# Expert retrieval: a tile's routing in two halves of four heads, and gathers that wait for their own half

## The chip, the cores and the metric

One core of one Trainium2 chip runs the whole program. The metric is device microseconds of one execution, the median of three runs: 9719.1 us (9714.61 to 9739.89).

## The reference, cut to what matters

The program is one inference step of a two-layer backbone. Each layer ends with an expert retrieval (PEER) over 5 tiles of 128 tokens, 128 context and 512 latent tokens. Only this part is touched:

```python
qh = (xb @ wq).reshape(t, 8, 2, 128)                       # 8 heads, 2 halves of the key
s = jnp.einsum('thpd,hpnd->thpn', qh, keys)                # 128 keys each
sv, si = lax.top_k(s, 16)                                  # 16 lists of 16 a token
cand = (sv[:, :, 0, :, None] + sv[:, :, 1, None, :]).reshape(t, 8, 256)
cidx = (si[:, :, 0, :, None] * 128 + si[:, :, 1, None, :]).reshape(t, 8, 256)
best, pos = lax.top_k(cand, 16)
e = jnp.take_along_axis(cidx, pos, -1)                     # 8 * 16 = 128 experts a token
g = jax.nn.softmax(best, -1)
act = jax.nn.gelu(jnp.einsum('thkd,td->thk', u_tab[e], xb))
return jnp.einsum('thk,thkd->td', g * act, v_tab[e])       # rows of 1024 floats
```

## The kernel before

`expert_stage` runs once a layer, over 5 tiles of 128 tokens (one token a partition) with 128 picks each. A pick is two gathers of POOL: an indirect DMA (L588) that brings a row of 1024 floats for each of the 128 tokens, 512 KB, from `peer_u` for the dot product and later one from `peer_v` for the weighted sum. That makes 640 + 640 gathers a layer.

All engines walk the same hand-written order, `expert_turns`, and each picks out what is its own. Turn n runs dot n (VectorE, L739: row times hidden vector, summed into one column of `hid`). LAG = 67 turns later, in turn n + 67, comes sum n: ScalarE builds a diagonal matrix of the weight (L655) and PE multiplies it with the row into `acc` (L621). Four diagonals are held. After every 64 dots VectorE and ScalarE make the GELU ("cube"), and two turns before the sums that need them the weights ("weights"). At the end of a tile come "mean" and "norm", and the 32 even ones among the last 64 sums are VectorE's (L765, L768).

Gathered rows stand in `row`, 16 slots that are used in turn, in the order of dots and sums in `expert_turns`. A gather waits until the slot's last user is done: a dot, or a sum. In turns 0 to 66 a turn has one gather, from turn 67 on two (dot n, then sum n - 67). The first gather of a tile waits for the tile's indices (semaphore `idx`).

The routing of a tile is VectorE's: a generator `route(i)` in 33 portions, one for each "route" entry of the order. Portions 0 to 15 are the 16 lists of 16 best keys (`top16`, L667 to L671, on 128 scores each); portion 16 adds the candidates of all 8 heads (L679, 128x2048); portions 17 to 24 are the best 16 of 256 candidates of each head; portion 25 makes a few small instructions (L687 to L694), whose result `best` goes to ScalarE's exponential (L644, order entry of BEST_PORTION); portions 26 to 31 turn the position into the two key numbers by a comparison with an iota, a product and a sum, each over 128x2048 (L699, L702, L704), twice; portion 32 writes the indices (L709) and the softmax (L711 to L713).

Tile 0's routing stands ahead of the first dot, whole. "scores 1" (PE and ScalarE: the key scores of tile 1) follows it. Tile i + 1's routing stands in tile i, one portion in every third turn: turns k = 4, 7, ... 100 of the tile.

Of the kernel before, what the change touches and what calls it, by code (L numbers as in the profile page):

```python
# [11 lines left out]
ALU = mybir.AluOpType  # L12
ACT = mybir.ActivationFunctionType
AX = mybir.AxisListType

P = 128
# [14 lines left out]
HEADS, NKEYS, TOPK = 8, 128, 16  # L31
HALF = 128
PICKS = HEADS * TOPK
# [388 lines left out]
DIAGS = 4  # L422
HALF_PICKS = PICKS // 2
LAG = HALF_PICKS + 3
PORTIONS = 33
BEST_PORTION = 25


def expert_turns():


    yield "scores", 0
    yield "hidden", 0
    for p in range(PORTIONS):
        yield "route", (0, p)
    yield "scores", 1
    for n in range(TILES * PICKS + LAG):
        i, k = n // PICKS, n % PICKS
        if i < TILES:
            yield "dot", n  # L440
        if k % HALF_PICKS == HALF_PICKS - 1 and i < TILES:
            yield "cube", n // HALF_PICKS
        if n >= LAG - 2 and (n - LAG + 2) % HALF_PICKS == 0 and n < TILES * PICKS + HALF_PICKS:
            yield "weights", (n - LAG + 2) // HALF_PICKS
        if n >= LAG:
# [12 lines left out]
    yield "mean", TILES - 1  # L458
    yield "norm", TILES - 1
# [7 lines left out]
def expert_stage(nc, e, l, s_rows):  # L467
# [3 lines left out]
    HP, LOW = 2 * HEADS, -3.0e38  # L471
# [10 lines left out]
    with Stage(nc, "expert") as st:  # L482
        row = st.sb("row", [P, SLOTS, D])
        x, h, junk = st.sb("x", [P, 2, D]), st.sb("h", [P, 2, D]), st.sb("junk", [P, 2, D])
# [18 lines left out]
        flat = lambda ap: ap.rearrange("p a b -> p (a b)")  # L503
        tile_of = lambda n: n // PICKS
        half = lambda j: slice(j % 2 * HALF_PICKS, (j % 2 + 1) * HALF_PICKS)
        N_CONST = 6

        def arrived(eng, kind, n):
# [5 lines left out]
        def summed(eng, count):  # L514

            eng.wait_ge(s.sum, done_by["pe"][count])
            if done_by["dve"][count]:
                eng.wait_ge(s.add, done_by["dve"][count])

        with nc.Block() as block:  # L520
# [106 lines left out]
            def _(act):  # L627
                act.wait_ge(s.const, 16 * N_CONST)
                for kind, n in expert_turns():
                    if kind == "scores":  # L630
# [5 lines left out]
                        for b in range(4):  # L636
                            act.wait_ge(s.mm, 4 * n + b + 1)
                            if b == 0 and n:
                                act.wait_ge(s.best, n)
# [21 lines left out]
            @block.vector  # L661
            def _(dve):
                step = Chain(dve, s.dve)
                wide16 = [P, HEADS, TOPK, TOPK]

                def top16(vals, rest, v16, i16):
                    step(dve.max(v16[:, 0:8], vals))  # L667
                    step(dve.max_index(i16[:, 0:8], v16[:, 0:8], vals))  # L668
# [2 lines left out]
                    step(dve.max_index(i16[:, 8:16], v16[:, 8:16], rest))  # L671

                def route(i):
                    for b in range(HP):
                        dve.wait_ge(s.sc, 4 * i + b // 4 + 1)
                        top16(sc[:, b, :], left[:], sv[:, b, :], si[:, b, :])
                        yield
                    svh = sv[:].rearrange("p (h s) k -> p h s k", s=2)
                    step(dve.tensor_tensor(cand[:], svh[:, :, 0, :].unsqueeze(3).to_broadcast(wide16),  # L679
                                           svh[:, :, 1, :].unsqueeze(2).to_broadcast(wide16), ALU.add))  # L680
                    yield
                    if i:
                        dve.wait_ge(s.exp, i)
                    for n in range(HEADS):
                        top16(flat(cand[:, n]), cleft[:], best[:, n, :], pos[:, n, :])
                        yield
                    step(dve.tensor_copy(tot[:, 0, :], best[:, :, 0]))  # L687
                    dve.tensor_tensor(best[:], best[:], tot[:, 0, :].unsqueeze(2).to_broadcast([P, HEADS, TOPK]),
                                      ALU.subtract).then_inc(s.best, 1)
                    posf = flat(pos[:])  # L690
                    step(dve.tensor_single_scalar(part[:, 0, :], posf, 4, ALU.logical_shift_right))
                    step(dve.tensor_single_scalar(part[:, 1, :], posf, 15, ALU.bitwise_and))
                    step(dve.tensor_copy(partf[:], part[:]))
                    step(dve.tensor_copy(sif[:], si[:]))  # L694
                    yield
                    sih = sif[:].rearrange("p (h s) k -> p h s k", s=2)
                    hv = hot[:].rearrange("p (h k) c -> p h k c", h=HEADS)
# [8 lines left out]
                    step(dve.tensor_scalar(ids[:, 2, :], ids[:, 0, :], float(NKEYS), base[:, 0:1], ALU.mult, ALU.add))  # L706
# [3 lines left out]
                    dve.wait_ge(s.exp, i + 1)  # L710
                    step(dve.tensor_reduce(tot[:, 0, :], ex[:, i % 2], AX.X, ALU.add))  # L711
                    step(dve.reciprocal(tot[:, 1, :], tot[:, 0, :]))
                    dve.tensor_tensor(ex[:, i % 2], ex[:, i % 2],  # L713
                                      tot[:, 1, :].unsqueeze(2).to_broadcast([P, HEADS, TOPK]), ALU.mult)\
                       .then_inc(s.g, 1)
                    yield

# [2 lines left out]
                for kind, n in expert_turns():  # L720
                    if kind == "route":
                        next(routes[n[0]])
                        if n[1] == PORTIONS - 1:
                            assert next(routes[n[0]], None) is None
                    elif kind == "hidden":
                        dve.wait_ge(s.x, 16 * (n + 1))
# [19 lines left out]
                        dve.tensor_tensor(c, c, a, ALU.mult).then_inc(s.cub, 1)  # L746
                    elif kind == "weights":
                        i = n // 2
                        dve.wait_ge(s.g, i + 1)
# [2051 lines left out]
```

## Time and profile before

| what | value |
|---|---|
| median of three runs | 9719.1 us |
| the profiled execution, its own time | 9733.38 us |
| its span, first to last instruction | 9731.6 us |
| PE, VectorE (DVE), ScalarE (ACT), GpSimd (POOL) busy | 7168.3, 5011.9, 1743.6, 3808.6 us |
| gathers (L588) | 2560, in two stages of 1280 |
| POOL busy in them | 2809 us (1421.7 + 1387.4) |
| dots (L739) | 1280, 1560.5 us |
| bytes of the gathers' queue | 1342.34 MB of 1936.00 MB |

Times are from the span's start. The expert stage of layer 0 gathers from about 3050 to 4835 us, that of layer 1 from about 7891 to 9696 us; in the page's 40 slices these are the ones where POOL is busy for 7 tenths and the DMA engines for 9. POOL's issue of a gather counts as busy, the transfer behind it is the DMA engines'. "A <- B" in a row of waits is idle time of A that ended when B was done; "issue" is time in which the engine waited for nothing that the profile shows.

### The profile page before, as it was taken

How to read it: one execution, taken by the hardware profiler on the slowest of the kernel's cores; microseconds unless marked ns; L12 is line 12 of the kernel's file. 1: busy time of each engine (PE TensorE's matmuls, PEld its weight loads, DVE VectorE, ACT ScalarE, POOL GpSimd, SP SyncE). 2: the span in 40 equal slices, each digit the busy share in tenths (PEclk: the TensorE clock that was granted, in tenths of full speed). 3: DMA queues.
4: the chain of work that ended last, by engine and by line, in shares of the span. 5: the costliest groups of instructions: out<-in, count | busy, mean ns of one | idle time of the engine just before them, and what ended most of it. 6: DMA issues, size and time to landing. Idle time of an engine off the chain costs nothing. (4 is left out here: it accounts for less than half of the span.)

```text
span 9731.6 us, 86153 instructions
## 1 busy us (share of the span) xinstructions
PE 7168.3 (74%) x32042; PEld 4736.7 (49%) x32042; DVE 5011.9 (52%) x7685; ACT 1743.6 (18%) x3270; POOL 3808.6 (39%) x2854
## 2 busy tenths in 40 slices
PE   5989568799761677777669885687987617777676
PEld 2877458799341222222238764587983402222222
DVE  3322757432547666665433226564325475666654
ACT  0012234222100111111100122342222001111111
POOL 0310512100213777777613104121002147777776
PEclk8989779888885999999989897798888859999999
DMA  4322430100425999999943224201014169999999
GB/s 167 117 97 84 164 130 36 44 32 20 177 74 195 368 380 379 380 374 407 358 165 114 95 96 173 102 36 44 32 45 161 71 221 367 372 378 378 369 398 360
DMA packets 637344, 1936.00 MB, mean 199 GB/s; under 512 B 70997, under 2 KB 142037, under 8 KB 632409
## 3 DMA queue, kind: packets, MB, share of 16 engines
q0 software_dynamic: 368640, 1342.34, 36.1%
q1 hardware_dynamic: 268298, 588.32, 16.8%
q8 instruction: 246, 4.03, 0.2%
q14 instruction: 160, 1.31, 0.0%
HBM read 1794.55 MB, written 142.19 MB: 199 GB/s over the span
## 5 line engine op out<-in xcount | busy, mean ns | idle before, releaser
L621 PE MATMUL expert_acc<-expert_row,expert_diag 128*128 128x512 f32 x4864 | 2404.8, 622 | 1181.7 <-DMA expert_row<-in_peer_v,expert_idx 769.6
L739 DVE CUSTOM_DVE_ANT_0 expert_junk<-expert_row,expert_h 128x1024 f32<-128x1024 f32 x1280 | 1560.5, 1226 | 1233.3 <-DMA expert_row<-in_peer_u,expert_idx 1196.2
L621 PEld LDWEIGHTS expert_acc<-expert_row,expert_diag 128*128 128x128 f32 x4864 | 852.3, 193 | 2729.1 <-issue 1388.0
L588 POOL DMA_INDIRECT expert_row<-in_peer_u,expert_idx x1280 | 1421.7, 1111 | 661.7 <-issue 389.6
L588 POOL DMA_INDIRECT expert_row<-in_peer_v,expert_idx x1280 | 1387.4, 1084 | 390.3 <-issue 275.6
L655 ACT ACTIVATE expert_diag<-expert_ident,expert_wt 128x128 f32<-128x128 f32 x1216 | 472.7, 399 | 2381.6 <-PE expert_acc L621 2303.1
L337 POOL TENSOR_TENSOR proj_wl<-proj_w,proj_wh 128x4096 fp32r<-128x4096 f32 (+1 forms) x40 | 354.8, 8870 | 1351.3 <-DVE proj_wh L385 1351.3
L1089 PE MATMUL mcols_ps<-mcols_w,hidden_hT 128*128 128x256 f32 x2560 | 619.3, 397 | 124.6 <-ACT mcols_o L1098 103.6
L314 PE MATMUL proj_ps<-proj_wl,proj_hT 128*128 128x512 f32 (+1 forms) x1600 | 629.7, 394 | 97.3 <-POOL proj_wl L337 97.3
L314 PE MATMUL proj_ps<-proj_wh,proj_hT 128*128 128x512 f32 (+1 forms) x1600 | 629.1, 393 | 0.0
L314 PE MATMUL proj_ps<-proj_wh,proj_hTl 128*128 128x512 f32 (+1 forms) x1600 | 628.6, 393 | 0.0
L1089 PEld LDWEIGHTS mcols_ps<-mcols_w,hidden_hT 128*128 128x128 f32 x2560 | 500.4, 200 | 229.8 <-ACT mcols_o L1098 119.5
L1930 POOL TENSOR_TENSOR scan_kl<-scan_hkT,scan_ex 128x1024 f32<-128x1024 f32 x70 | 176.9, 2528 | 936.8 <-ACT scan_ex L1895 936.8
L314 PEld LDWEIGHTS proj_ps<-proj_wl,proj_hT 128*128 128x128 f32 x1600 | 303.3, 190 | 167.6 <-issue 98.8
L2585 POOL TENSOR_TENSOR rw_kd<-rw_x,rw_dec 128x1024 f32<-128x1024 f32 x10 | 23.5, 2351 | 834.1 <-ACT rw_emid L2531 834.1
L327 ACT COPY proj_o<-proj_ps 128x512 f32<-128x512 f32 (+1 forms) x120 | 69.6, 580 | 1539.1 <-PE proj_ps L314 1539.1
L314 PEld LDWEIGHTS proj_ps<-proj_wh,proj_hT 128*128 128x128 f32 x1600 | 303.3, 190 | 69.0
L314 PEld LDWEIGHTS proj_ps<-proj_wh,proj_hTl 128*128 128x128 f32 x1600 | 303.1, 189 | 68.8
L327 DVE COPY proj_o<-proj_ps 128x512 f32<-128x512 f32 (+1 forms) x80 | 54.6, 683 | 541.8 <-PE proj_ps L314 541.8
L1415 POOL TENSOR_TENSOR gprep_xs<-gprep_xs,gprep_cw 128x1536 f32<-128x1536 f32 x10 | 37.3, 3734 | 740.1 <-DMA gprep_rope<-in_rope 733.6
L918 PE MATMUL merge_ps<-merge_wb,merge_yT 128*128 128x512 f32 x640 | 301.9, 635 | 25.4 <-DVE merge_mix L1027 18.7
L381 DVE SCALAR_TENSOR_TENSOR proj_dist<-proj_w 128x2048 f32<-128x2048 f32 (+1 forms) x80 | 214.3, 2678 | 161.5 <-PE proj_ps L314 158.9
(453 smaller groups left out, 10836.2 us busy)
## 6 DMA issues: line engine op xcount, KB each, us to landing
proj_w<-in_w_in SPq DMA_DIRECT2D x30, 2048.0 KB, 9.8
mod_w<-in_w_mod SPq DMA_DIRECT2D x24, 2048.0 KB, 7.7
mcols_w<-in_w_in SPq DMA_DIRECT2D x32, 1024.0 KB, 6.7
scratch_PR<-proj_o SPq DMA_DIRECT2D x30, 1024.0 KB, 5.3
rprep_xs<-scratch_PR SPq DMA_DIRECT2D x30, 928.0 KB, 12.7
gprep_xs<-scratch_PR SPq DMA_DIRECT2D x30, 768.0 KB, 8.5
scratch_RQ<-rprep_res SPq DMA_DIRECT2D x10, 2304.0 KB, 7.9
rw_x<-scratch_RQ SPq DMA_DIRECT2D x40, 512.0 KB, 6.9
```

What stands on the lines that cost most here:

```text
L314: mm = pe.matmul(ps[:, m, 0:width], ours[:, k, m * P:(m + 1) * P], theirs[:, b, k, 0:width], start=(k == 0 and n_product == 0), stop=(k == ...
L327: copy(o[:, b, m, 0:width], ps[:, m, 0:width]).then_inc(s, 1)
L337: pool.tensor_tensor(w_low[:, b, :, cols], w[:, b, :, cols], w_high[:, b, :, cols], ALU.subtract).then_inc(s_low, 1)
L381: dve.scalar_tensor_tensor(out=dist[:, :, cols], in0=w[:, b, blocks, cols], scalar=4097.0, in1=w[:, b, blocks, cols], op0=ALU.mult, op1=AL ...
L588: pool.indirect_dma_start(out=slot(kind, n), out_offset=None, in_=e.peer_u if kind == "dot" else e.peer_v, in_offset=bass.IndirectOffsetOn ...
L621: mm = pe.matmul(acc[:, i % 2, c, :], diag[:, done % DIAGS, :], slot("sum", n)[:, c * CHUNK:(c + 1) * CHUNK], start=(k == 0), stop=(k == P ...
L655: act.activation(diag[:, done % DIAGS, :], ident[:], ACT.Copy, scale=wt[:, k:k + 1])\
L739: dve.tensor_tensor_reduce(junk[:, n % 2], slot("dot", n), h[:, i % 2], 1.0, 0.0, ALU.mult, ALU.add, hid[:, k:k + 1]).then_inc(s.dot, 1)
L918: mm = pe.matmul(ps[:, n_mm % 4, :], lhs, rhs, start=(c == 0), stop=(c == depth - 1))
L1089: mm = pe.matmul(self.ps[:, 0:self.W], self.hT[:, k, m * P:(m + 1) * P], self.w[:, c % 2, k, :], start=(k == 0), stop=(k == KD - 1))
L1415: step(pool.tensor_tensor(xs[:, 1, :], xs[:, 1, :], cw[:, 1, :], ALU.mult))
L1930: pool.tensor_tensor(kl[:, v % 2], hkT[:], ex[:, v % 2], ALU.mult).then_inc(h.kl, 1)
```

## The change

The 33 portions become 2 x 17, one set for heads 0 to 3 and one for heads 4 to 7: 8 key lists, the candidates of 4 heads, 4 candidate lists, the small instructions, twice the three one-hot instructions (now in one portion, over 64 picks), and the indices and softmax of 64 picks. POOL waits for indices at every 64th dot, for its own half. Semaphores `best`, `exp`, `idx` and `g` count halves. Of tile 0 the first 17 portions stand ahead of the first dot, the others one each behind dots 0 to 16; "scores 1" follows in turn 17. Tile 1 is routed at every second turn, k = 22 to 88 of tile 0; later tiles at every third, k = 4 to 103. The wait for old sums before the indices are overwritten counts the same half of two tiles before.

```diff
-PORTIONS = 33
-BEST_PORTION = 25
+PORTIONS = 17
+BEST_PORTION = 13
...
-    yield "scores", 1
     for n in range(TILES * PICKS + LAG):
         i, k = n // PICKS, n % PICKS
         if i < TILES:
             yield "dot", n
+        if n < PORTIONS:
+            yield "route", (0, PORTIONS + n)
+        if n == PORTIONS:
+            yield "scores", 1
...
-            if k % 3 == 1 and 1 <= k // 3 <= PORTIONS:
-                yield "route", (i + 1, k // 3 - 1)
+            p = (k - 22) // 2 if i == 0 else (k - 4) // 3
+            if 0 <= p < 2 * PORTIONS and k == ((22 + 2 * p) if i == 0 else (4 + 3 * p)):
+                yield "route", (i + 1, p)
...
-                    if kind == "dot" and n % PICKS == 0:
-                        pool.wait_ge(s.idx, tile_of(n) + 1)
+                    if kind == "dot" and n % HALF_PICKS == 0:
+                        pool.wait_ge(s.idx, n // HALF_PICKS + 1)
...
-                    elif kind == "route" and n[1] == BEST_PORTION:
-                        i = n[0]
-                        act.wait_ge(s.best, i + 1)
-                        act.activation(ex[:, i % 2], best[:], ACT.Exp).then_inc(s.exp, 1)
+                    elif kind == "route" and n[1] % PORTIONS == BEST_PORTION:
+                        i, part_no = n[0], n[1] // PORTIONS
+                        act.wait_ge(s.best, 2 * i + part_no + 1)
+                        act.activation(ex[:, i % 2, of_part(part_no)], best[:, of_part(part_no)], ACT.Exp)\
+                           .then_inc(s.exp, 1)
...
                 def route(i):
-                    for b in range(HP):
+                    for h in range(2):
+                        yield from route_part(i, h, of_part(h), half(h))
+
+                def route_part(i, h, hs, ks):
+                    wide4 = [P, HEADS // 2, TOPK, TOPK]
+                    for b in range(HEADS * h, HEADS * (h + 1)):
                         dve.wait_ge(s.sc, 4 * i + b // 4 + 1)
                         top16(sc[:, b, :], left[:], sv[:, b, :], si[:, b, :])
                         yield
...
                     for k in range(2):
-                        step(dve.tensor_tensor(hot[:], partf[:, k, :].unsqueeze(2).to_broadcast([P, PICKS, TOPK]),
-                                               iota[:].unsqueeze(1).to_broadcast([P, PICKS, TOPK]), ALU.is_equal))
+                        step(dve.tensor_tensor(hot[:, ks],
+                                               partf[:, k, ks].unsqueeze(2).to_broadcast([P, HALF_PICKS, TOPK]),
+                                               iota[:].unsqueeze(1).to_broadcast([P, HALF_PICKS, TOPK]), ALU.is_equal))
+                        step(dve.tensor_tensor(hv, hv, sih[:, hs, k, :].unsqueeze(2).to_broadcast(wide4), ALU.mult))
+                        step(dve.tensor_reduce(ids[:, k, ks], hot[:, ks], AX.X, ALU.add))
                         yield
-                        step(dve.tensor_tensor(hv, hv, sih[:, :, k, :].unsqueeze(2).to_broadcast(wide16), ALU.mult))
-                        yield
-                        step(dve.tensor_reduce(ids[:, k, :], hot[:], AX.X, ALU.add))
-                        yield
...
                     if i >= 2:
-                        summed(dve, PICKS * (i - 1))
-                    dve.tensor_tensor(idx[:, i % 2], ids[:, 2, :], ids[:, 1, :], ALU.add).then_inc(s.idx, 1)
+                        summed(dve, PICKS * (i - 2) + HALF_PICKS * (h + 1))
+                    dve.tensor_tensor(idx[:, i % 2, ks], ids[:, 2, ks], ids[:, 1, ks], ALU.add).then_inc(s.idx, 1)
```

## Rows read from the trace of the kernel before

**Rows 1.** Waits of POOL, 3040 to 4840: us in total, times, longest.

```profile
POOL expert_row L588 <- issue: 346.0, 1135, 0.3
...
POOL expert_row L588 <- PE expert_acc L621: 43.9, 144, 0.3
```

**Rows 2.** Busy time in stretches: length, each engine (instructions), clock, DMA share, GB/s.

```profile
3062.39:3177.35 114.96, 0.46 (x1) 0.47 (x2) 111.12 (x292) 1.25 (x5) 93.60 (x71) 0.50 0.92 324
...
4400.00:4560.00 160.00, 121.84 (x251) 42.41 (x250) 77.70 (x130) 24.62 (x63) 121.90 (x126) 1.00 1.03 408
```

**Rows 3.** Waits of VectorE for gathered rows, 2975 to 3177.

```profile
DVE expert_junk L739 <- DMA expert_row<-in_peer_u,expert_idx: 6.1, 3, 3.8
```

**Rows 4.** VectorE's instructions in order: start, duration; tile 0's routing, layer 0.

```profile
2981.25 0.29 DVE L667 MAX8 expert_sv<-expert_sc 128x8 f32<-128x128 f32 x1 [3.71 <-ACT expert_sc L640]
...
3010.72 2.29 DVE L679 TENSOR_TENSOR expert_cand<-expert_sv 128x2048 f32<-128x2048 f32 x1
3013.05 0.43 DVE L667 MAX8 expert_best<-expert_cand 128x8 f32<-128x256 f32 x1
...
3015.56 0.43 DVE L667 MAX8 expert_best<-expert_cand 128x8 f32<-128x256 f32 x1
...
3034.71 2.29 DVE L699 TENSOR_TENSOR expert_hot<-expert_partf,expert_iota 128x2048 f32<-128x2048 f32 x1
...
3048.97 0.29 DVE L709 TENSOR_TENSOR expert_idx<-expert_ids 128x128 int32<-128x128 f32 x1
...
3049.74 0.29 DVE L713 TENSOR_TENSOR expert_ex<-expert_ex,expert_tot 128x128 f32<-128x128 f32 x1
```

**Rows 5.** The same view: VectorE's instructions of 1024 and of 64 columns.

```profile
2975.06 1.23 DVE L730 TENSOR_TENSOR expert_h<-expert_x,expert_scale 128x1024 f32<-128x1024 f32 x1 [29.79 <-DMA expert_beta<-in_ln_b]
...
3176.10 0.23 DVE L756 TENSOR_TENSOR expert_wt<-expert_wt,expert_th 128x64 f32<-128x64 f32 x1
```

**Rows 6.** The same view for POOL: the first gather of layer 0, the fourteenth.

```profile
3049.55 1.11 POOL L588 DMA_INDIRECT expert_row<-in_peer_u,expert_idx  x1 [136.94 <-DVE expert_idx L709]
...
3066.57 1.98 POOL L588 DMA_INDIRECT expert_row<-in_peer_u,expert_idx  x1 [0.30 <-issue]
```

**Rows 7.** The same view for VectorE: dots 5, 6 and 67.

```profile
3064.23 1.23 DVE L739 CUSTOM_DVE_ANT_0 expert_junk<-expert_row,expert_h 128x1024 f32<-128x1024 f32 x1
...
3065.38 1.22 DVE L739 CUSTOM_DVE_ANT_0 expert_junk<-expert_row,expert_h 128x1024 f32<-128x1024 f32 x1
...
3177.38 1.22 DVE L739 CUSTOM_DVE_ANT_0 expert_junk<-expert_row,expert_h 128x1024 f32<-128x1024 f32 x1
```

**Rows 8.** Gathers (L588) in stretches: length, POOL busy (count), clock, DMA share, GB/s.

```profile
3049.50:3100.50 51.00, 41.00 (x33) 0.50 0.91 326
...
3049.50:3181.00 131.50, 106.20 (x83) 0.50 0.91 320
3181.00:3268.60 87.60, 69.96 (x58) 1.00 0.95 344
...
7890.60:8025.70 135.10, 109.77 (x83) 0.51 0.90 314
8025.70:8112.50 86.80, 69.12 (x58) 0.98 0.95 347
```

**Rows 9.** Gathers, turns 4 to 102: tiles 1 to 3 (first, sum of six), tile 4.

```profile
3342.90:3626.40 283.50, 223.15 (x198) 0.98 0.98 373
...
sum 1716.60, POOL 1354.33; mean POOL 225.72
...
sum 525.10, POOL 404.38; mean POOL 202.19
```

**Rows 10.** Waits of ScalarE for the routing, 3040 to 4840.

```profile
ACT expert_ex L644 <- DVE expert_best L688: 36.2, 4, 10.7
```

**Rows 11.** Gathers, turns 79 to 102: sum of six in tiles 1 to 3, then tile 4.

```profile
sum 434.84, POOL 347.04; mean POOL 57.84
...
sum 133.97, POOL 104.69; mean POOL 52.35
```

More of the change, by code:

```diff
@@ L505, in expert_stage @@
         half = lambda j: slice(j % 2 * HALF_PICKS, (j % 2 + 1) * HALF_PICKS)
+        of_part = lambda h: slice(h * HEADS // 2, (h + 1) * HEADS // 2)
         N_CONST = 6
@@ L638, in _ @@
                             if b == 0 and n:
-                                act.wait_ge(s.best, n)
+                                act.wait_ge(s.best, 2 * n)
                             act.copy(flat(sc[:, 4 * b:4 * b + 4, :]), ps[:, b % 2, :]).then_inc(s.sc, 1)
-                    elif kind == "route" and n[1] == BEST_PORTION:
-                        i = n[0]
-                        act.wait_ge(s.best, i + 1)
-                        act.activation(ex[:, i % 2], best[:], ACT.Exp).then_inc(s.exp, 1)
+                    elif kind == "route" and n[1] % PORTIONS == BEST_PORTION:
[3 more added lines that the diff above has]
+                           .then_inc(s.exp, 1)
                     elif kind == "cube":
@@ L663, in _ @@
                 step = Chain(dve, s.dve)
-                wide16 = [P, HEADS, TOPK, TOPK]
                 def top16(vals, rest, v16, i16):
@@ L678, in route @@
                     svh = sv[:].rearrange("p (h s) k -> p h s k", s=2)
-                    step(dve.tensor_tensor(cand[:], svh[:, :, 0, :].unsqueeze(3).to_broadcast(wide16),
-                                           svh[:, :, 1, :].unsqueeze(2).to_broadcast(wide16), ALU.add))
+                    step(dve.tensor_tensor(cand[:, hs], svh[:, hs, 0, :].unsqueeze(3).to_broadcast(wide4),
+                                           svh[:, hs, 1, :].unsqueeze(2).to_broadcast(wide4), ALU.add))
                     yield
@@ L682, in route @@
                     if i:
-                        dve.wait_ge(s.exp, i)
-                    for n in range(HEADS):
+                        dve.wait_ge(s.exp, 2 * i)
+                    for n in range(HEADS // 2 * h, HEADS // 2 * (h + 1)):
                         top16(flat(cand[:, n]), cleft[:], best[:, n, :], pos[:, n, :])
                         yield
-                    step(dve.tensor_copy(tot[:, 0, :], best[:, :, 0]))
-                    dve.tensor_tensor(best[:], best[:], tot[:, 0, :].unsqueeze(2).to_broadcast([P, HEADS, TOPK]),
+                    step(dve.tensor_copy(tot[:, 0, hs], best[:, hs, 0]))
@@ L689, in route @@
+                    dve.tensor_tensor(best[:, hs], best[:, hs],
+                                      tot[:, 0, hs].unsqueeze(2).to_broadcast([P, HEADS // 2, TOPK]),
                                       ALU.subtract).then_inc(s.best, 1)
[L690 to L693, printed above, removed]
@@ L694, in route @@
-                    step(dve.tensor_copy(sif[:], si[:]))
+                    posf = flat(pos[:, hs])
+                    step(dve.tensor_single_scalar(part[:, 0, ks], posf, 4, ALU.logical_shift_right))
+                    step(dve.tensor_single_scalar(part[:, 1, ks], posf, 15, ALU.bitwise_and))
+                    step(dve.tensor_copy(partf[:, :, ks], part[:, :, ks]))
+                    step(dve.tensor_copy(sif[:, HEADS * h:HEADS * (h + 1)], si[:, HEADS * h:HEADS * (h + 1)]))
                     yield
@@ L696, in route @@
                     sih = sif[:].rearrange("p (h s) k -> p h s k", s=2)
-                    hv = hot[:].rearrange("p (h k) c -> p h k c", h=HEADS)
+                    hv = hot[:, ks].rearrange("p (h k) c -> p h k c", h=HEADS // 2)
                     for k in range(2):
-                        step(dve.tensor_tensor(hot[:], partf[:, k, :].unsqueeze(2).to_broadcast([P, PICKS, TOPK]),
-                                               iota[:].unsqueeze(1).to_broadcast([P, PICKS, TOPK]), ALU.is_equal))
-                        yield
-                        step(dve.tensor_tensor(hv, hv, sih[:, :, k, :].unsqueeze(2).to_broadcast(wide16), ALU.mult))
-                        yield
-                        step(dve.tensor_reduce(ids[:, k, :], hot[:], AX.X, ALU.add))
-                        yield
@@ L706, in route @@
-                    step(dve.tensor_scalar(ids[:, 2, :], ids[:, 0, :], float(NKEYS), base[:, 0:1], ALU.mult, ALU.add))
-                    if i >= 2:
-                        summed(dve, PICKS * (i - 1))
-                    dve.tensor_tensor(idx[:, i % 2], ids[:, 2, :], ids[:, 1, :], ALU.add).then_inc(s.idx, 1)
-                    dve.wait_ge(s.exp, i + 1)
-                    step(dve.tensor_reduce(tot[:, 0, :], ex[:, i % 2], AX.X, ALU.add))
-                    step(dve.reciprocal(tot[:, 1, :], tot[:, 0, :]))
@@ L713, in route @@
-                    dve.tensor_tensor(ex[:, i % 2], ex[:, i % 2],
-                                      tot[:, 1, :].unsqueeze(2).to_broadcast([P, HEADS, TOPK]), ALU.mult)\
+                        step(dve.tensor_tensor(hot[:, ks],
+                                               partf[:, k, ks].unsqueeze(2).to_broadcast([P, HALF_PICKS, TOPK]),
+                                               iota[:].unsqueeze(1).to_broadcast([P, HALF_PICKS, TOPK]), ALU.is_equal))
+                        step(dve.tensor_tensor(hv, hv, sih[:, hs, k, :].unsqueeze(2).to_broadcast(wide4), ALU.mult))
@@ new lines, in route_part @@
+                        step(dve.tensor_reduce(ids[:, k, ks], hot[:, ks], AX.X, ALU.add))
+                        yield
+                    step(dve.tensor_scalar(ids[:, 2, ks], ids[:, 0, ks], float(NKEYS), base[:, 0:1], ALU.mult, ALU.add))
+                    if i >= 2:
+                        summed(dve, PICKS * (i - 2) + HALF_PICKS * (h + 1))
+                    dve.tensor_tensor(idx[:, i % 2, ks], ids[:, 2, ks], ids[:, 1, ks], ALU.add).then_inc(s.idx, 1)
+                    dve.wait_ge(s.exp, 2 * i + h + 1)
@@ L715, in route @@
+                    step(dve.tensor_reduce(tot[:, 0, hs], ex[:, i % 2, hs], AX.X, ALU.add))
+                    step(dve.reciprocal(tot[:, 1, hs], tot[:, 0, hs]))
+                    dve.tensor_tensor(ex[:, i % 2, hs], ex[:, i % 2, hs],
+                                      tot[:, 1, hs].unsqueeze(2).to_broadcast([P, HEADS // 2, TOPK]), ALU.mult)\
                        .then_inc(s.g, 1)
@@ L722, in _ @@
                         next(routes[n[0]])
-                        if n[1] == PORTIONS - 1:
+                        if n[1] == 2 * PORTIONS - 1:
                             assert next(routes[n[0]], None) is None
@@ L748, in _ @@
                         i = n // 2
-                        dve.wait_ge(s.g, i + 1)
+                        dve.wait_ge(s.g, n + 1)
                         if n >= 2:
```

## The prediction

> **What bounds the kernel now.** The slices of the page and the table above show that only the two expert stages have POOL busy at 7 tenths and DMA at 9; the change touches nothing else, so I read layer 0's stage and then compared layer 1. I began with who POOL waits for: after its first gather it waits for nothing longer than 0.3 us, 1135 plus 144 times, the step between two of its own instructions [rows 1]. No freed slot is ever late: the gather stream is the chain on which the stage's end hangs. How fast the stream goes depends on VectorE. With no routing beside it, 126 gathers take 160 us, 1.27 each; over turns 5 to 66 of tile 0 VectorE is busy 111.1 of 115.0 us and 71 gathers take that long, 1.62 each [rows 2]. In that first stretch VectorE itself is full: from the first routing instruction to dot 67 it waits for rows only three times, 6.1 us in all, 3.8 of it for the first row [rows 3]. So before turn 67 two engines run without a gap, VectorE and POOL; after it POOL alone does.
>
> **The change part by part.** *The routing of one tile, now.* It starts at 2981.25 and its last instruction ends at 3050.03: 68.8 us. Its pieces: 16 key lists (3010.72 - 2981.25) / 16 = 1.84 each; the sums of candidates, 2.33; eight candidate lists of 2.51, to 3033.1; six small instructions, 1.6, to 3034.71; six wide one-hot instructions of 2.33 (13.9); five small ones, 1.4 [rows 4].
>
> *The same in halves.* The lists only divide. A wide instruction of 1024 columns takes 1.23 and a step of 0.03, so 1.26 against half of 2.33: seven per half, +0.7. The small ones take 0.23 at 64 columns against 0.29 at 128 [rows 4, 5], 79%: of 3.0 us the half keeps 0.87 more than its share. Bounds for these are 0 (cost by width) and 1.5 (no cost by width); I take 0.87, the nearest row. A half is then 34.4 + 1.55 = 35.9 us and a route 3.1 us dearer (1.4 to 4.4).
>
> *The first gather.* It waits for the first half only, and goes out about 33 us before 3049.55 [rows 6]. That is what the change offers, 2 x 33 us in two layers, if nothing else holds the stream.
>
> *What holds it.* There are 16 slots; gather 17 needs the slot of dot 0, and so on. In turns 0 to 16 VectorE runs a dot (1.15 apart [rows 7]) and a portion of half two in each turn: 17 x 1.15 + 35.9 = 55.5 us. Turn 17 thus starts at 2981.25 + 35.9 + 3.8 + 55.5 = 3076.5, and by then 16 + 17 = 33 gathers have been let go. Before, the 33rd had gone at 3100.5 [rows 8]: the lead is down to 24 us. From turn 22 a portion of tile 1 stands at every second dot: 1.15 + 1.84 / 2 = 2.07 us a turn against 1.62 a gather, so POOL stays at its slot limit until turn 67, where the sums' gathers join.
>
> *VectorE to dot 67.* All of it is VectorE's own work in both kernels, so I compare the work. Route 0 costs +3.1. Of tile 1's route the old order has put 21 portions ahead (16 key lists, the sums, four lists: 41.8), the new one 23 (half one, 35.9, and six lists, 11.1: 47.0): +5.2. The two short waits behind the first row (2.3 us) go, since a portion stands between the dots now. Sum +6.0: dot 67, which began at 3177.38 [rows 7], begins at about 3183.4 and ends at 3184.5.
>
> *The 84th gather* (turn 75, slot of dot 67) therefore cannot go before about 3184.6. Before, it went just behind 3181.0, 131.5 us from the first one's mark; in layer 1 135.1 us [rows 8]. Dot 67 ended 129.0 after the same mark, will end 135.0 after it, and VectorE does the same in both layers: +3.6 us in layer 0, 0 in layer 1. The head start is spent before the stream becomes the bound, because VectorE had no hole to put half two in.
>
> *From there to turn 104*, 58 gathers, took 87.6 and 86.8 us [rows 8], against 58 x 1.27 = 73.7 free. Routing left on VectorE: 24.5 us before, in portions to turn 100; 24.9 now, to turn 88. If the loss goes with VectorE's routing time, nothing changes. If it goes with the stretch over which VectorE is full, 27 gathers (to turn 88) go at (131.5 - 51.0) / 50 = 1.61 and 31 at 1.27: 82.9, so -4.7 and -3.9. I take the middle, -2.3 and -2.0. The start of the stage sums to +3.6 - 2.3 - 2.0 = -0.7 us for both layers (-5 to +3.6).
>
> *Tiles 1 to 3* route the next tile every third turn as before. 198 gathers there take 1716.6 / 6 = 286.1 us, and in tile 4, without routing, 525.1 / 2 = 262.6 [rows 9]: 23.5 us of stream for 68.8 us of routing, 0.34 each. The 3.1 us dearer route costs 1.1 a tile, six times: +6.4 (0 if the stream doesn't feel it; 18.6 if one for one).
>
> *Added waits.* POOL's second wait for indices in a tile has all later gathers behind it, but half two is done at turn 16, and needed at turn 64. ScalarE now stands twice a tile at the exponential, with the diagonals for PE behind it; the four such stops cost 36.2 us in all, 10.7 at most [rows 10], and four finished diagonals are ahead of PE; POOL's slots reach eight turns back, 20 us. I cost it at nothing; a stop longer than that cover would show as POOL waiting for PE. The scores of tile 1 move behind 17 dots, past no DMA; the first list that reads them comes at turn 22, nine dots and about 9 us of portions after ScalarE is free for them. The write of the indices waits for sums 37 and more turns old.
>
> *Sum.* -0.7 + 6.4 = +5.7 us on the profiled 9733.4. That execution lies 14.3 above the median 9719.1, so 9724.8, **9725**. The bounds give -5 to +22: 9714 to 9741.
>
> **A rule beside the rows.** A gather's issue takes POOL 121.9 / 126 = 0.97 us in the free stretch [rows 2], and 1.98 at 3066.57, where dots stand back to back [rows 6, 7]. The Trainium skill, SBUF — State Buffer, section "SBUF: two separate sides", says that VectorE and GpSimd take turns at one pair of ports, locked for a whole instruction (a VectorE instruction with two SBUF inputs counts against a GpSimd one that reads SBUF), and warns that descriptors can't be written meanwhile. The trace agrees: 1.01 us more is less than one dot. By that rule moving half two beside gathers slows them, which the slot limit hides here, and shorter one-hot instructions would block for a shorter time; the second is the second rival below.
>
> **The rivals.** (1) *The lead survives.* If the stream and not VectorE were what turn 67 waits for, 24 us a layer would stay: -48 + 6.4, 9677. For it: POOL has no idle time in the old trace. Against it: neither has VectorE, and a dot frees the slot. (2) *Narrow one-hot instructions get in POOL's way less.* In turns 79 to 102, with those instructions, 48 gathers take 434.84 / 6 = 72.5 against 133.97 / 2 = 67.0 in tile 4 [rows 11]: 5.5 a tile. Halved instructions could halve that: eight times -2.7, -22, so 9703. Against it: three now stand in one portion, 0.03 apart. (3) *Slower.* Those three together push the next dot by 3.8 us instead of 2.33. If each of four blocks a tile costs the stream the 1.45 more and the dearer route counts one for one, a tile loses 5.8 + 3.1 = 8.9, six times 53: 9772. It decides from 5 us a tile on. For it: the stream feels routing everywhere; against it: six blocks become four. (4) *The second half doesn't come between the dots as meant*: POOL or ScalarE holds it behind a wait, VectorE's work stays in its old order, and only the dearer routes are left, 2 x 3.1 + 6.4: 9732.
>
> **How the numbers follow.** Forecast 0.62, rival 1 0.09, rival 2 0.12 (0.05 of it beyond 0.3%), rival 3 0.13, rival 4 0.04. A measurement of this kernel can tell about 0.3%, 29 us, from no change. Faster: 0.09 + 0.05 = 0.14. Slower: 0.13. Same: 0.73. The range goes from 9690, below rival 2, to 9755, the nearer half of rival 3; rival 1 and the rest of rival 3 stay out, some 0.16.
>
> **What would show it.** The first gather about 35 us after the routing begins (68.3 before); POOL waiting for VectorE's dots between the 25th gather or so and the 83rd; dot 67 within 4 us of 6 us later, counted from the first routing instruction; the 58 gathers behind it at 83 to 88 us; tiles 1 to 3 at 286 to 289. Wrong if POOL never waits for a dot (rival 1), or if the tiles' 198 gathers move by over 4 us (rivals 2 and 3).

## The result: faster by 0.7%, in the tiles and not at the start

The changed kernel takes 9655.6 us, median of five runs (9637.4 to 9675.4), against 9719.1; the ratio is 0.9931 (0.9910 to 0.9953), so 46 to 87 us less. The forecast was 9725, no change, with a range from 9690 to 9755. The profiled execution spans 9673.6 us, 58.0 less than the one of before; it is the longest of the five, 20 us above their median, as the one of before is 14 above its own.

Cut at the same places, in us from the first list of a layer (layer 0, layer 1):

| stretch | before | after | forecast of the difference |
|---|---|---|---|
| first list to first gather | 68.3, 68.3 | 35.7, 35.7 | -33 |
| first list to dot 67 | 196.1, 196.2 | 202.3, 201.4 | +6.0 |
| first list to the 84th gather | 199.8, 203.4 | 203.8, 202.9 | +3.6, 0 |
| the 58 gathers to turn 104 | 87.6, 86.8 | 86.4, 81.3 | -2.3, -2.0 |
| tiles 1 to 3, turns 128 to 512 | 1079.3, 1091.8 | 1059.0, 1061.6 | +3.2 each |
| tile 4, to the last dot's gather | 332.8, 337.2 | 336.3, 331.6 | 0 |
| whole stage, to the last sum | 1859.5, 1882.0 | 1847.0, 1835.8 | |

The start came out as worked out, and it gives next to nothing. Of the 58.7 us by which the two stages became shorter, 50.5 lie in tiles 1 to 3, where I had 6.4 us more.

Who POOL waits for in layer 0's stage of the changed kernel (us in total, times, longest), to be read beside [rows 1]:

```profile
POOL expert_row L593 <- issue: 305.5, 1002, 0.3
POOL expert_row L593 <- DVE expert_idx L718: 103.6, 1, 103.6
POOL expert_row L593 <- PE expert_acc L626: 75.7, 248, 0.3
POOL expert_row L593 <- DVE expert_hid L748: 49.9, 29, 3.4
```

The last line is new: 29 times POOL stands until a dot has freed its slot, 49.9 us, for the first time at the 28th gather. The start in order of time (start, duration), beside [rows 4, 6, 7]:

```profile
2980.91 0.30 DVE L671 MAX8 expert_sv<-expert_sc 128x8 f32<-128x128 f32 x1 [3.72 <-ACT expert_sc L645]
...
3016.61 1.11 POOL L593 DMA_INDIRECT expert_row<-in_peer_u,expert_idx  x1 [103.64 <-DVE expert_idx L718]
...
3076.69 0.97 POOL L593 DMA_INDIRECT expert_row<-in_peer_u,expert_idx  x1 [3.44 <-DVE expert_hid L748]
...
3183.24 1.23 DVE L748 CUSTOM_DVE_ANT_0 expert_junk<-expert_row,expert_h 128x1024 f32<-128x1024 f32 x1
...
3184.75 1.68 POOL L593 DMA_INDIRECT expert_row<-in_peer_u,expert_idx  x1 [2.05 <-DVE expert_hid L748]
```

The first gather is 33 us earlier (3016.61 against 3049.55), the 33rd still waits 3.44 us for a dot, dot 67 begins at 3183.24 (worked out: 3183.4), and the 84th gather goes at 3184.75 (worked out: 3184.6), freed by that dot. The gathers in stretches (length, POOL busy, count), beside [rows 8, 9, 11]: the first 83, the 58 behind them in layer 0, then the sums over the six tiles and over both tile 4s for turns 4 to 102, and the same for turns 79 to 102.

```profile
3016.50:3184.60 168.10, 101.78 (x83) 0.52 0.79 263
...
3184.70:3271.07 86.37, 68.68 (x58) 1.00 0.94 341
...
sum 1656.48, POOL 1294.20; mean POOL 215.70
...
sum 522.87, POOL 402.14; mean POOL 201.07
...
sum 388.90, POOL 301.06; mean POOL 50.18
...
sum 131.68, POOL 102.42; mean POOL 51.21
```

A routing tile's 198 gathers went from 286.1 to 1656.5 / 6 = 276.1 us, tile 4's stayed (262.6 and 261.4). Most of the 10.0 us lies in turns 79 to 102: 72.5 before, 64.8 now, no longer than in tile 4 (65.8). POOL's busy time fell by as much as the tiles' length, 1354.3 - 1294.2 = 60.1 of 60.1 us over the six: the same number of issues, shorter on the mean. Four more traces have the code of before in these tiles (the probes below, which differ from it in tile 4 alone); there a tile takes 284.0 to 287.2 us, so 10 us stand clear of the spread.

### The profile page after: what moved, and what is told of

Its sections match the earlier page's. It is cut to its first block and busy times, and to the rows that moved or that the text cites. A ratio compares the mean times of both kernels' runs of the same rounds, so it can differ in the third digit from the quotient of the medians.

```text
span 9673.6 us, 86345 instructions
## 1 busy us (share of the span) xinstructions
PE 7161.2 (74%) x32042; PEld 4744.6 (49%) x32042; DVE 5033.0 (52%) x7865; ACT 1742.9 (18%) x3280; POOL 3733.0 (39%) x2854
## 5 line engine op out<-in xcount | busy, mean ns | idle before, releaser
L593 POOL DMA_INDIRECT expert_row<-in_peer_u,expert_idx x1280 | 1355.9, 1059 | 676.7 <-issue 373.3
```

What stands on the lines that cost most here:

```text
L593: pool.indirect_dma_start(out=slot(kind, n), out_offset=None, in_=e.peer_u if kind == "dot" else e.peer_v, in_offset=bass.IndirectOffsetOn ...
```

## The experiments

All are timed against the kernel before on their own chip, so ratios are compared, not microseconds. There are three theories of why the routing costs the gathers less: *width*, POOL's issue is held by long VectorE instructions; *count*, each portion costs, whatever is in it; *place*, the one-hot instructions stood badly, behind the norm. Against all three stands a fourth, that the *early gathers* bring the gain after all.

**The start alone and the tiles alone.** `halves_no_interleave` is the changed kernel in the old order:

```diff
-    for p in range(PORTIONS):
+    for p in range(2 * PORTIONS):
         yield "route", (0, p)
+    yield "scores", 1
...
-        if n < PORTIONS:
-            yield "route", (0, PORTIONS + n)
-        if n == PORTIONS:
-            yield "scores", 1
...
-            p = (k - 22) // 2 if i == 0 else (k - 4) // 3
-            if 0 <= p < 2 * PORTIONS and k == ((22 + 2 * p) if i == 0 else (4 + 3 * p)):
+            p = (k - 4) // 3
+            if 0 <= p < 2 * PORTIONS and k == 4 + 3 * p:
```

> The changed kernel with the order of before: all 34 portions of tile 0 ahead of the first dot, scores of tile 1 behind them, tile 1 at every third turn from 4 like the others. What is left is the routing in halves. My arithmetic of the start says that interleaving is worth nothing there (VectorE has the same work before dot 67): then this kernel has the whole gain, 9650 to 9670, and its first gather comes 71 us after the first list. If the early gathers were what made the changed kernel faster, it is at 9715 to 9735.

Ratio 0.9911 (0.9892 to 0.9929): the whole gain without any interleaving. One thing in the expectation was wrong: the first gather still goes 35.7 us after the first list, since POOL waits for half one alone, and 16 rows lie ready when the first dot comes. `interleave_whole_tiles` is the complement; tiles 2 to 4 go back to the 33 wide portions:

```diff
...
-                routes = [route(i) for i in range(TILES)]
+                routes = [route(i) if i < 2 else route_whole(i) for i in range(TILES)]
...
```

> The complement: tiles 0 and 1 in halves and in the changed kernel's order, with the first gathers after half a routing, but tiles 2 to 4 routed whole with the wide instructions, in the portions and turns of before. If the gain is in the tiles (all of width, count and place say so), 9705 to 9725 is left; if it is in the early gathers, 9650 to 9675.

1.0005 (0.9991 to 1.0018): no gain. Both together settle the place: not the early gathers, but how tiles 2 to 4 are routed beside the stream.

**Which part of the routing.** `narrow_only` and `merged_only` start from the kernel before:

```diff
-                        step(dve.tensor_tensor(hot[:], partf[:, k, :]...
+                        for j in range(2):
+                            ks = half(j)
+                            step(dve.tensor_tensor(hot[:, ks], partf[:, k, ks]...
                         yield
```

> The kernel before, with one edit: each of the six one-hot instructions of a tile (L699, L702, L704, 128x2048) is given as two of 128x1024 in the same portion, at the same turn. The changed kernel lost 9 to 16 us in five of the six tiles that route with POOL at work, and I take that for one of three causes. Width theory: a gather's issue stands still for as long as a VectorE instruction with two tensor inputs runs, so shorter ones cost the stream less; then this edit alone gives most of it, 9665 to 9690 (a tile of routing 5 to 8 us shorter, the stretch of turns 79 to 102 from 72.5 to about 67 us). Count theory: what costs is each portion that pushes a dot out of step, whatever is in it; then nothing, 9715 to 9730. Place theory: what costs is that the one-hot instructions stood in turns 82 to 97, right behind the norm and beside the hidden vectors of the next tile; then nothing, 9715 to 9730.

0.9957 (0.9941 to 0.9972), 42 us less, from the same instructions cut in two and nothing else moved. (The expectation's 9 to 16 us in five tiles is not quite what the trace of the changed kernel shows: in turns 4 to 102 five tiles lost 7.3 to 15.0 us, the sixth 0.5.)

```diff
+                        if k == 0:
+                            yield
+                        yield
                         step(dve.tensor_tensor(hot[:], ...ALU.is_equal))
-                        yield
                         step(dve.tensor_tensor(hv, hv, ...ALU.mult))
-                        yield
                         step(dve.tensor_reduce(ids[:, k, :], hot[:], AX.X, ALU.add))
                         yield
+                        if k == 1:
+                            yield
```

> The kernel before, with one edit: the three one-hot instructions of a pass, still 128x2048, stand in one portion (turns 88 and 94 of a tile) and the four portions that they leave stay empty. Width theory: three wide ones in a row block as long as three apart, no gain or up to 20 us slower, 9715 to 9740. Count theory: four disturbances fewer a tile, some 1 us each of the 0.7 us mean of a portion, six tiles: 9690 to 9705. Place theory: they stay behind the norm, 9715 to 9730.

1.0023 (1.0008 to 1.0038), slower. Fewer portions don't help: count falls, and so does place as the main cause, since the narrow ones gained where they stood. The sums of the gathers in the six routing tiles, turns 4 to 102 and then 79 to 102, of `narrow_only`:

```profile
sum 1669.41, POOL 1307.12; mean POOL 217.85
...
sum 398.50, POOL 310.69; mean POOL 51.78
```

of `halves_no_interleave`:

```profile
sum 1648.30, POOL 1286.04; mean POOL 214.34
...
sum 381.14, POOL 293.33; mean POOL 48.89
```

and of `merged_only`:

```profile
sum 1725.50, POOL 1363.25; mean POOL 227.21
...
sum 446.71, POOL 358.90; mean POOL 59.82
```

Against 1716.6 and 434.84 before, the narrow instructions alone take 7.9 us a tile off (36.3 / 6 = 6.1 of it in turns 79 to 102), the halves 11.4, the changed kernel 10.0. Each of these is one execution, and the six tiles of one trace differ by 10 to 12 us among themselves, so the order of the three isn't shown by them.

**What holds the issue.** The same comparison of tile 2's routing in the two kernels (start, duration); before:

```profile
3574.05 2.35 DVE L699 TENSOR_TENSOR expert_hot<-expert_partf,expert_iota 128x2048 f32<-128x2048 f32 x1
3574.08 0.94 POOL L588 DMA_INDIRECT expert_row<-in_peer_u,expert_idx  x1 [0.30 <-issue]
...
3575.32 1.89 POOL L588 DMA_INDIRECT expert_row<-in_peer_v,expert_idx  x1 [0.31 <-issue]
```

and in `narrow_only`:

```profile
3572.38 2.54 DVE L701 TENSOR_TENSOR expert_hot<-expert_partf,expert_iota 128x1024 f32<-128x1024 f32 x2
3572.41 0.94 POOL L588 DMA_INDIRECT expert_row<-in_peer_v,expert_idx  x1 [0.30 <-issue]
...
3573.65 0.94 POOL L588 DMA_INDIRECT expert_row<-in_peer_u,expert_idx  x1 [0.30 <-issue]
```

In both an issue begins 0.03 us after the comparison and takes 0.94. The next one falls into the middle of the wide comparison and takes 1.89; in the narrow pair, which takes longer in all, it takes 0.94.

Four probes put useless work on VectorE in tile 4 of the kernel before, which routes nothing. Only the inserted line differs, and in `probe_narrow` the turns (40 instead of 20). Each ran once, so what is compared is a stretch of the trace and not the whole time:

```diff
+                    elif kind == "probe":            # probe_wide, turns 4, 7 ... 61
+                        step(dve.tensor_tensor(flat(dump[:]), flat(keys[:]), flat(keys[:]), ALU.add))
```

> The kernel before, with work of no use added on VectorE in tile 4, which routes nothing: behind 20 dots (every third turn from 4 to 61) one addition of two constant tensors, 128x2048, about 2.3 us each. Read is how long the 120 gathers of turns 4 to 63 of tile 4 take; undisturbed they need 60 x 2.555 = 153 us. Width theory with two inputs (POOL stands still while such an instruction runs): 1.4 us each, as the comparisons and products of the one-hot stretch cost, 175 to 185. VectorE-time theory (0.34 us of stream for each us of VectorE, as in my sum): 46.6 x 0.34 = 16, so 166 to 172.

> The same place and turns, but the 20 additions are sums along 16 elements, one input, 128 results from 128x2048, the same 2.3 us each. If POOL stands still only for instructions with two tensor inputs: 153 to 162. If any long instruction of VectorE holds it: 175 to 185, like the additions. VectorE-time theory: 166 to 172.

> The same total of additions in pieces: 40 of 128x1024, 1.26 us each, one behind two of every three dots from turn 4 to 62; 50 us of VectorE instead of 46.6. Width theory: clearly cheaper than 20 wide ones, 155 to 168. VectorE-time theory: no cheaper, 168 to 173. Count theory: dearer than 20 of any kind, since there are twice as many.

> The probe of 20 wide additions in tile 4 again, each cut into two of 128x1024 that follow each other at once (20 x 2.5 us of VectorE at the same turns). The wide ones made the 120 gathers of turns 4 to 63 take 180.5 and 188.2 us, sums with one input 174.0 and 171.6, 40 narrow ones at separate turns 158.2 and 156.2, nothing 154 to 156. Hole theory: VectorE has 1.3 us free between two dots; what doesn't fit pushes the next dot out of step with the gathers, and it is the dot that holds the issue; then a pair costs what a sum of that length costs, 171 to 178. Hold theory: the issue stands only while one instruction with two inputs runs, and slips in between two narrow ones; then 155 to 163.

The 120 gathers of turns 4 to 63 of tile 4 in both layers (length, POOL busy, count). Before:

```profile
4422.27:4576.43 154.16, 117.58 (x120) 1.00 1.03 408
9281.85:9437.77 155.92, 119.34 (x120) 1.00 1.02 400
```

probe_wide:

```profile
4431.81:4612.29 180.48, 143.90 (x120) 0.97 0.95 350
9301.63:9489.78 188.15, 151.57 (x120) 1.00 0.93 340
```

probe_reduce:

```profile
4441.98:4615.94 173.96, 137.38 (x120) 0.96 0.97 361
9323.07:9494.65 171.58, 134.98 (x120) 0.99 0.98 367
```

probe_narrow:

```profile
4446.50:4604.70 158.20, 121.61 (x120) 1.00 1.01 398
9308.22:9464.39 156.17, 119.58 (x120) 1.00 1.02 402
```

probe_pair:

```profile
4440.43:4594.47 154.04, 117.44 (x120) 1.00 1.03 409
9293.61:9450.52 156.91, 120.32 (x120) 1.00 1.02 401
```

Twenty additions of 2048 columns cost 29.3 us a layer. The same work in pieces of 1024 costs 2.1 at separate turns and 0.4 in pairs, although VectorE is busy a little longer; in the ten traces without a probe in tile 4 the stretch takes 153.4 to 157.3 us, so neither of these two costs stands clear of that spread. A price per us of VectorE, on which my sum rested, gave 16 for each of the four; the 17.7 of the sums comes near it, but the pieces don't. The hole theory falls with the pairs: 2.5 us in one piece of time, and free.

One insertion of probe_wide in order of time shows how (start, duration):

```profile
4466.25 2.28 DVE L732 TENSOR_TENSOR expert_dump<-expert_keys 128x2048 f32<-128x2048 f32 x1
4467.44 1.91 POOL L594 DMA_INDIRECT expert_row<-in_peer_u,expert_idx  x1 [0.30 <-issue]
4468.57 1.22 DVE L747 CUSTOM_DVE_ANT_0 expert_junk<-expert_row,expert_h 128x1024 f32<-128x1024 f32 x1
4469.65 0.95 POOL L594 DMA_INDIRECT expert_row<-in_peer_v,expert_idx  x1 [0.30 <-issue]
```

The issue at 4467.44 begins in the middle of the addition, is not done before 4469.35, 0.8 us after the addition's end at 4468.53, and takes 1.91 instead of 0.94. In probe_pair:

```profile
4479.31 1.01 POOL L594 DMA_INDIRECT expert_row<-in_peer_u,expert_idx  x1 [0.30 <-issue]
4479.44 2.48 DVE L733 TENSOR_TENSOR expert_dump<-expert_keys 128x1024 f32<-128x1024 f32 x2
4480.63 0.94 POOL L594 DMA_INDIRECT expert_row<-in_peer_v,expert_idx  x1 [0.30 <-issue]
4481.87 0.94 POOL L594 DMA_INDIRECT expert_row<-in_peer_u,expert_idx  x1 [0.30 <-issue]
4481.95 1.22 DVE L748 CUSTOM_DVE_ANT_0 expert_junk<-expert_row,expert_h 128x1024 f32<-128x1024 f32 x1
```

POOL's issues start 1.24 us apart (0.94 and a step of 0.30), and a VectorE instruction of 1024 columns also takes 1.24 from start to start. The three issues shown begin 0.06 to 0.13 us ahead of an instruction's start, and none is held by it (the first takes 1.01 because the dot of 4478.28 isn't over). An instruction of 2048 columns spans two issues, and the second falls into its middle. In probe_reduce:

```profile
4466.13 2.28 DVE L732 TENSOR_REDUCE expert_dump<-expert_keys 128x128 f32<-128x2048 f32 x1
4467.32 0.94 POOL L594 DMA_INDIRECT expert_row<-in_peer_u,expert_idx  x1 [0.30 <-issue]
4468.45 1.22 DVE L747 CUSTOM_DVE_ANT_0 expert_junk<-expert_row,expert_h 128x1024 f32<-128x1024 f32 x1
4468.56 1.92 POOL L594 DMA_INDIRECT expert_row<-in_peer_v,expert_idx  x1 [0.31 <-PE expert_acc L627]
```

The sum has one input, and the issue inside it takes 0.94. The next one, at 4468.56, starts 0.11 into the dot that the sum has pushed, and that one is held, 1.92. So long work with one input costs too, 17.7 us a layer, by putting the dots out of step: over this stretch of both layers the issues inside dots are held for 46.4 us instead of 11.9, those inside the sums for 0.9.

The starts and ends of all 14 traces make the rule exact. 9896 issues began inside a dot, a comparison or product of the one-hot work, or an addition of a probe, 0.06 us or more after its start and at least 0.2 us before its end: every one ended 0.80 to 0.83 us after that instruction did. 2082 began between 0.1 us before such a start and 0.02 us after it, and none of them took over 1.2 us. So an issue that begins just inside a wide instruction is held longest; layer 1 of the kernel before has one:

```profile
8053.54 2.29 DVE L699 TENSOR_TENSOR expert_hot<-expert_partf,expert_iota 128x2048 f32<-128x2048 f32 x1
8053.58 3.06 POOL L588 DMA_INDIRECT expert_row<-in_peer_u,expert_idx  x1 [0.30 <-issue]
```

Counted over the whole traces (for each of the 2560 issues, which VectorE instruction of over 0.6 us ran 0.13 us after its start, and how much longer than 0.94 it took): before, 44 issues began inside a wide comparison or product and took 0.77 us longer on the mean, 33.7 us together; 19 inside a wide sum, under 0.01; 1186 inside a dot, 0.30, 354.9 together. In `narrow_only` 45 inside comparisons or products, 0.08, 3.4 together, and 339.8 in dots. That is 45 us less, where the medians differ by 42 and the two profiled executions by 37. In the changed kernel dots account for 314.4.

In turns 4 to 102 of the six routing tiles alone this time fell from 240.0 us before to 179.9 in the changed kernel. Those 60.1 us are all that the gathers there became faster by. 23.5 of them were inside comparisons and products, 5.7 inside the sums of candidates, and 27.6 inside dots, as many as before and as long, but met by the issues at other points.

The Trainium skill, SBUF — State Buffer, section "Who interferes with whom", says that a VectorE instruction with two SBUF inputs contends with a GpSimd one that reads SBUF and one with a single input, outside the two-port modes, doesn't, and that the order of issue decides which of them waits. The rows agree: 0.77 us against under 0.01, and an issue that begins first isn't held. They differ from the Trainium skill where the same section says of a probe that a `tensor_tensor` didn't stall a DMA, and infers why: the issues of these gathers it holds, by 1.91 - 0.94 = 0.97 us in the middle of `probe_wide`'s additions. The Trainium skill's warning that I cited in the prediction, that descriptors can't be written meanwhile, is one about those two-port modes.

**Narrower still.** `quarter_width` cuts the one-hot instructions of `halves_no_interleave` to 128x512:

```diff
+                        for j in range(2):
...
-                        step(dve.tensor_tensor(hot[:, ks],
+                            step(dve.tensor_tensor(hot[:, qs],
```

> The kernel with halves and without interleaving (first run's halves_no_interleave, 9630), with each one-hot instruction cut once more: 128x512, two heads at a time, six in a portion. Width theory: the stretches around these portions still cost 1.8 + 1.9 us a tile in that kernel; a third to two thirds of it goes, six tiles, so 9605 to 9625, the dearer instructions (some 0.13 us more for each pair, 1.6 us of VectorE a tile) on the other side. If 1024 columns are already short enough to fit between two issues of POOL: 9625 to 9645.

0.9942 (0.9924 to 0.9960), a miss: dearer than 0.9911, though the intervals overlap by a little, so shorter is not better as such. Issues inside the comparisons at 512 columns are held again (44 of them, 0.21 each); they no longer last as long as POOL's step. That accounts for a part: turns 4 to 102 of the routing tiles take only 1654.4 - 1648.3 = 6 us more in all, and most of the rest lies in stretches where both kernels run the same instructions, with issues held inside dots there for 54 us instead of 34. Why, stays open; before and the four probes, which have the same code in those stretches, show 39 to 58 us there, so part of it may be chance.

**The start, term by term.** `halves_wait_whole` is `halves_no_interleave` with the gathers held until a tile is routed whole:

```diff
-                        pool.wait_ge(s.idx, n // HALF_PICKS + 1)
+                        pool.wait_ge(s.idx, 2 * tile_of(n) + 2)
```

> The kernel with halves and without interleaving, but POOL waits for both halves of a tile at each of its waits: no gather goes before tile 0 is routed whole. What differs is the start alone: the first 16 rows aren't there when the first dot asks, so VectorE waits some 6 us for rows as before. By my arithmetic (VectorE is full from there to dot 67) 6 us a layer come back: 9635 to 9650. If early gathers carry more of the gain, 9660 to 9700.

0.9916 (0.9900 to 0.9932); by time the two can't be told apart, by the trace the 84th gather goes 203.2 and 202.9 us after the first list instead of 196.2 and 196.2. Early gathers are worth 7 us a layer, the wait for the first rows. `tile1_later` is the changed kernel with tile 1 spread:

```diff
-            p = (k - 22) // 2 if i == 0 else (k - 4) // 3
-            if 0 <= p < 2 * PORTIONS and k == ((22 + 2 * p) if i == 0 else (4 + 3 * p)):
+            p = (k - 22) // 3 if i == 0 else (k - 4) // 3
+            if 0 <= p < 2 * PORTIONS and k == ((22 + 3 * p) if i == 0 else (4 + 3 * p)):
```

> The changed kernel with tile 1 routed at every third turn from 22 (22 to 121) instead of every second: eight portions fewer ahead of dot 67, 15.7 us of VectorE. If VectorE's own work sets dot 67, as I forecast, dot 67 begins 15 us earlier after the first list (187 instead of 202) and the 84th gather goes 188 to 192 us after it (203.8 and 202.9 in the changed kernel, 196.3 in the one without interleaving); the rest of tile 1's routing then lies beside two gathers a turn and gives 4 to 6 us back a layer. Together 9630 to 9650. If the stream sets the start, nothing changes: 9650 to 9670.

0.9900 (0.9882 to 0.9919), the lowest of all, though not told apart from 0.9911. Dot 67 begins 185.9 us after the first list in both layers (expected 187), the 84th gather goes at 188.3 and 188.2, and the 58 behind it give some back, 88.3 and 87.1. VectorE's work ahead of dot 67 does set the start.

**The findings together.** `one_per_turn` is the changed kernel with each narrow instruction in a portion of its own:

```diff
-PORTIONS = 17
+PORTIONS = 21
...
+            turns = [22 + 5 * p // 2 if i == 0 else 1 + 3 * p for p in range(2 * PORTIONS)]
+            if k in turns:
+                yield "route", (i + 1, turns.index(k))
...
+                        yield
                         step(dve.tensor_tensor(hv, hv, ...ALU.mult))
+                        yield
                         step(dve.tensor_reduce(ids[:, k, ks], hot[:, ks], AX.X, ALU.add))
```

> A kernel that puts the findings together: the changed kernel with each narrow one-hot instruction in a portion of its own (21 portions a half), tile 1 from turn 22 at five turns for two portions (22 to 124), later tiles at every third turn from 1 to 124; tile 0's second half behind dots 0 to 20. By the probes a single 1.26 us instruction costs the stream next to nothing, so some 1.5 us a tile of the one-hot stretches goes against the kernel with three in a portion, and the start is that of tile1_later or better: 9605 to 9635, ratio 0.988 to 0.991. If the larger number of portions is what costs, 9640 to 9665.

0.9930 (0.9911 to 0.9948), a miss. Its profiled execution has the shortest routing tiles of all (1639.4), but it is also the fastest of its six (9627.1; the median is 9654.2), and one execution is not the median. What brings the others back isn't settled.

## Why the prediction was wrong

*Right: the start.* The first gather 33 us earlier, the slot limit from the 28th gather on (about the 25th, said the forecast), dot 67 6 us later by the account of VectorE's work, the 84th gather within 0.5 us of the figures for both layers, the 58 behind it at 86.4 and 81.3 against 85.3 and 84.8. Rival 1 is refuted, though the measured time is nearer to its 9677 than to the forecast: `interleave_whole_tiles` has the early gathers and no gain. With `tile1_later` the same account held at other numbers. One reading was off: 3100.5 in [rows 8] is the end of a window, the 33rd gather began at 3098.3, so the lead at turn 17 was 22 us and not 24, and rival 1's time 9682; the forecast doesn't rest on it.

*Wrong: "The 3.1 us dearer route costs 1.1 a tile, six times: +6.4."* Measured: -10.0 a tile over turns 4 to 102, -60 for six instead of +6.4. The 0.34 us of stream for each us of routing was a mean over instructions of different kinds; I used it as a price by VectorE's time. The probes show that there is no such price: additions over the same columns cost 29.3 us a layer in 46 us of VectorE, and 0.4 in 50, by the length of the piece. What sets the cost is how long an issue stands inside an instruction with two inputs, and that time fell by the measured 60 us. Even the bounds, 0 and 18.6, excluded a gain without a reason. My own sign of being wrong, 198 gathers that move by over 4 us, did come.

*The rival that held was too small.* Rival 2 named the mechanism, shorter one-hot instructions, and weighed the rule that carries it. It halved the 5.5 us that turns 79 to 102 cost above tile 4, -2.7 a tile; narrowing alone took 6.1 there, since at 1024 columns the instructions fall in step with the issues and cost next to nothing, not half. Its objection, that three stand in one portion, was the wrong one: in the halves, with three in a portion, turns 79 to 102 take 381.14 / 6 = 63.5 us, no longer than tile 4. I had the 2.29 us of [rows 4] beside the issue's 0.94 and its step of 0.30 [rows 6] and didn't lay the starts of both engines side by side.

*The rest.* `narrow_only` has 42 of the 67 us by ratio, and 7.9 of 10.0 us a tile by one trace each. By held time the 12.9 us between the two traces' routing tiles are 5.7 inside the sums of candidates, which the halves narrow too, 3.7 inside dots and the rest in small parts; single executions differ by as much, so only that the halves without interleaving are faster than `narrow_only` (0.9911 against 0.9957) is shown, not by which part.

## What to carry to other kernels

Where one engine's short, regular issues are the bound, work on another engine beside them is not priced by its time: look at what the issue falls into, and cut instructions with two inputs to the length of the issue's own step, so that the issue comes ahead of their start. An early start is worth only what its consumers can take before the next bound: count the work of the engine that frees the slots first. And a mean cost per us over mixed work gives no sign for a change that alters the mix.

## What was not expected of the hardware

A gather's issue on POOL of 0.94 us takes up to 3.06 when it starts just inside a two-input VectorE instruction of 2.29 us, and ends 0.80 to 0.83 us after that instruction wherever in it it began; ahead of the start, or within 0.02 us after it, it takes 0.94. Inside an instruction with a single input it isn't held. Two steps that happen to agree, 1.24 us of POOL and 1.24 of a 1024-column instruction, make that collision all but vanish, and 512 columns bring some of it back. Executions of one kernel differ more than I had allowed for, 9637 to 9675 for the changed kernel and 9627 to 9675 for `one_per_turn`, so the whole time of one execution can't place a difference of 20 us.
